# The second gate matrix: loaded right behind the first, split by ScalarE between the embedding copies

**Trace summary.** The page is one execution under the profiler, slowest core; times in us unless marked ns, Lnnn a source line. Parts: engine busy times, 40 slices in busy tenths (PEclk is TensorE's granted clock), DMA queues, the critical chain, the costliest instruction groups (busy, mean ns, idle before and its releaser), DMA issues.

```text
span 1138.4 us, 14825 instructions
## 1 busy us (share of the span) xinstructions
PE 975.3 (86%) x5700; PEld 655.7 (58%) x5700; DVE 459.3 (40%) x855; ACT 318.2 (28%) x570; POOL 237.9 (21%) x333
## 2 busy tenths in 40 slices
PE   7999983998889788897999988893797978877798
PEld 6886872554444344576868566783553534443376
DVE  3458645111111111874369967646121111111583
ACT  3422211221222122413261354421221212222521
POOL 1011113242323221153000000012342322221135
PEclk9999995998999999898999999996799999999989
DMA  9544029999999997545322300109999999999601
GB/s 348 188 130 171 38 92 382 370 379 401 370 396 385 400 402 302 222 130 197 111 74 75 111 1 1 56 37 366 332 385 388 390 379 390 385 394 399 251 39 55
DMA packets 63003, 282.39 MB, mean 248 GB/s; under 512 B 16096, under 2 KB 19296, under 8 KB 46304
## 3 DMA queue, kind: packets, MB, share of 16 engines
q1 hardware_dynamic: 45200, 254.85, 58.1%
q0 software_dynamic: 11424, 21.00, 5.6%
q10 hardware_dynamic: 6320, 5.71, 1.5%
HBM read 275.23 MB, written 23.07 MB: 262 GB/s over the span
## 4 chain that ended last, share of the span: by engine, by line
PE 60%; DMA 27%; DVE 8%; ACT 2%; issue 2%; POOL 1%; SPq 0%; POOLq 0%; DVEq 0%; ACTq 0%
DMA wa<-in_e_w_in 25%; PE ps L1195 11%; PE ps L1083 9%; PE ps L1084 9%; PE ps L1085 9%; PE ps L1209 5%; PE ps L1062 2%; PE ps L1187 2%; PE ps L1036 2%; PE ps L1069 1%; PE ps L1180 1%; PE ps L978 1%; PE ps L1015 1%; PE ps L1003 1%; PE ps L995 1%
## 5 line engine op out<-in xcount | busy, mean ns | idle before, releaser
L1195 PE MATMUL ps<-wa,XT 128*64 128x256 f32 x1920 | 242.3, 410 | 68.6 <-DMA wa<-in_e_w_in 66.3
L1195 PEld LDWEIGHTS ps<-wa,XT 128*64 128x64 f32 x1920 | 146.9, 148 | 183.9 <-DMA wa<-in_e_w_in 79.5
L1594 DVE TENSOR_TENSOR XT<-XT,ps 128x128 f32<-128x128 f32 x64 | 18.4, 287 | 369.7 <-ACT XT L872 369.7
L1209 PE MATMUL ps<-wb,XT 128*64 128x512 f32 x480 | 115.8, 604 | 0.0
L591 POOL TENSOR_TENSOR scale<-scale,minus_half 128x1 f32<-128x1 f32 x20 | 30.5, 1525 | 368.7 <-DVE scale L1527 368.7
L868 ACT ACTIVATE XT<-ps 128x256 f32<-128x256 f32 x64 | 24.5, 383 | 280.3 <-PE ps L1195 280.3
L1085 PE MATMUL ps<-wb_r,XT_r 128*128 128x512 f32 x256 | 101.6, 397 | 0.0
L1597 DVE COPY B<-ps 64x512 f32<-64x512 f32 x64 | 44.4, 694 | 77.0 <-PE ps L1209 77.0
L1519 DVE TENSOR_TENSOR wa_r<-wa,wb_r 128x1024 fp32r<-128x1024 f32 x56 | 66.2, 1218 | 17.4 <-ACT wb_r L768 17.2
L634 POOL DMA_INDIRECT y_rows<-B,sts x60 | 56.2, 936 | 49.4 <-POOL sts L665 48.4
L878 ACT ACTIVATE B<-ps 64x512 f32<-64x512 f32 x64 | 37.6, 588 | 95.5 <-PE ps L1209 95.5
(11 more groups left out here) (229 smaller groups left out, 1587.9 us busy)
## 6 DMA issues: line engine op xcount, KB each, us to landing
wa<-in_e_w_in SPq DMA_DIRECT2D x60, 2048.0 KB, 27.3
wb<-in_e_w_out SPq DMA_DIRECT2D x60, 1024.0 KB, 22.4
wa<-in_ple_gw SPq DMA_DIRECT2D x4, 2048.0 KB, 18.4
wa<-y_rows SPq DMA_DIRECT2D x8, 1024.0 KB, 12.9
wa<-in_a_w_in SPq DMA_DIRECT2D x3, 2048.0 KB, 19.3
wa<-in_b_w_in SPq DMA_DIRECT2D x3, 2048.0 KB, 8.1
wa<-in_a_w_out SPq DMA_DIRECT2D x2, 2048.0 KB, 8.3
C<-in_e_w_in SPq DMA_DIRECT2D x4, 1024.0 KB, 9.8
```

The costliest lines, as they stand in the source:

```text
L1195: last = mm(ps[n * BLK:(n + 1) * BLK, 2 + k, 0:FF], XGT[k][:, c, :], tile[:, c, n * FF:(n + 1) * FF], start=(c == 0), stop=(c == KD - 1))
L1209: last = mm(ps[n * BLK:(n + 1) * BLK, 4 + 2 * k + n, :], HT[k][:, c, :], tile[:, c, n * BANK:(n + 1) * BANK], start=(c == 0), stop=(c == 1))
```

**Starting point.**

| what | value |
|---|---|
| median of 3 runs | 1139.85 us (1139.65 to 1144.9) |
| the profiled execution's own time / its span | 1140.18 us / 1138.4 us |
| TensorE busy | 975.3 us (86%) |
| VectorE busy | 459.3 us (40%) |
| ScalarE busy | 318.2 us (28%) |
| GpSimd busy | 237.9 us (21%) |
| DMA rate in slices 7 to 15 of 40 (experts of layer 0) | 370 to 403 GB/s, last one 302 |
| mean granted TensorE clock | 0.939 of full speed |

**Reference program.**

```python
for i in range(DEPTH):
    ...
    x = _layer_norm(ALPHA * x + mix, ln1_g[i], ln1_b[i])
    ffn = hier_moe(x, r_wg[i], r_bg[i], r_we[i], r_be[i], e_w_in[i], e_w_out[i])
    x = _layer_norm(ALPHA * x + ffn, ln2_g[i], ln2_b[i])
    x = x + (p[i] @ ple_w[i]) * jax.nn.sigmoid(x @ ple_gw[i] + ple_gb[i])
```

**Change tried.** The load of the second gate half is issued right behind the first one, ahead of the wait for `moe_done` and of all rows of `y_rows`. ScalarE makes the high parts of that half one by one behind every second copy of the embeddings' products; before, it made two of them ahead of the first tile's high part and two behind it. VectorE's order is as it was. It is the same in both layers.

```diff
@@ sync engine (issues the loads)
                 sp.dma_start(PIN, p[l, 0].rearrange("(i p) n -> p i n", p=P)).then_inc(ple_in, 16)
                 sp.dma_start(PLW, ple_w[l].rearrange(FLAT, p=P)).then_inc(ple_in, 16)
-                load_wa(WA_GW[l], half(ple_gw[l], 0))
+                for n in range(NB):
+                    load_wa(WA_GW[l] + n, half(ple_gw[l], n))
...
                 for i in range(NT):
                     sp.dma_start(RR[l][i], y_view[i * P:(i + 1) * P]).then_inc(rr_full[i], 16)
-                    if i == 0:
-                        load_wa(WA_GW[l] + 1, half(ple_gw[l], 1))
@@ scalar engine
                 for q in range(NT * NB):
                     i, n = q // NB, q % NB
                     copy_job(PP[:, i, n * BANK:(n + 1) * BANK], "pp", l, i, n)
+                    if q % 2:
+                        weights_high("g", l, 1, (q // 2,))
...
                 name = "x2a" if l == 0 else "x2b"
-                weights_high("g", l, 1, range(PARTS // 2))
                 turned_high(name, 0, "g")
-                weights_high("g", l, 1, range(PARTS // 2, PARTS))
```

**Effect.** About level: a run takes 0.40% more time than it did.

The changed kernel takes 1145.36 us (median of 17 runs, 1142.12 to 1151.21) against 1141.28 us of the kernel before in the same pool of runs (17 runs, 1138.89 to 1145.08). The medians differ by 4.1 us. The ratio taken over all the runs is 1.0040, 95% interval 1.0028 to 1.0051: slower by 4.6 us (3.2 to 5.8), or 0.4%.

What follows compares the result with a forecast made beforehand. Bound by the serial stretch from last scatter to first gate product, then VectorE's pace. +0.9 - 0.4 us in layer 0 and +0.6 in layer 1 make +1.1, taken as +0.7: 1140.5 us, range 1138 to 1143.5.

Steps and rivals of the forecast that it cites:

- The price of the last scatter: Last scatter of each layer, ahead of the read-back: stays at 3.5 us, having already run beside the first half's load.
- its rival: Last scatter shares DMA engines with a load: 8.7 us, read-back up to 5.2 us later per layer, 1150 us; given little.
- The queue term: Rows of tile 0 land behind the second gate half; combine starts 0.9 us later in layer 0, 0.6 in layer 1.
- The 0.4 us taken off the sum: Read-back in both layers may have lost time to the load behind it before: +0.7 us taken instead of +1.1.
- ScalarE's 0.4 us: Layer 0, tile 0: without VectorE's 0.87 us wait for ScalarE, the token's low part starts 0.4 us earlier; layer 1 nothing.
- The high parts moved ahead delay no product: ScalarE's high parts of the second gate half fill gaps between copies and delay no product; no time counted.
- nothing waits for the rows of tiles 1 to 3: Read-back behind tile 0: these rows come earlier, but nothing waits for them; no time counted.

**Why the prediction was wrong.**

The prediction said 1140.5 us, 1138 to 1143.5, no change. Measured were 1145.4 us, a ratio of 1.0040 (1.0028 to 1.0051). Slower by 4.6 us is still within half a per cent, which it had given 0.93, but the time lies above the range, and the main term of its sum was the wrong one.

**Main cause.** The early load of the second gate half is still running when the last expert's output rows are scattered. The scatter then lands after 5.5 us instead of 3.05 (layer 1), and the read-back of the rows of tile 0, the combine and the first gate product all wait for it, once in each of the two layers. GpSimd itself is as fast as before: the scatter instruction takes it 0.9 us in both kernels. With the load moved alone, ScalarE as before, the kernel had the same ratio, 1.0043 (1.0024 to 1.0063). With everything changed but 7/8 of the first half's load left out, so that the traffic ends earlier, it had 1.0005 (0.9990 to 1.0019).

**The price of the last scatter: the step that failed.** The prediction left the scatter at 3.5 us because "the last scatters already ran beside the first half's load". The rows of the kernel before show otherwise (stretch, length, busy time of PE, PEld, DVE, ACT and POOL, granted clock, DMA share, GB/s); first before, then the changed kernel:

```profile
448.00:450.00 2.00, 1.71 (x8) 0.29 (x4) 0.86 (x2) 0.83 (x2) 0.41 (x1) 1.00 0.25 96
```

```profile
448.00:450.00 2.00, 2.00 (x10) 0.59 (x10) 0.41 (x2) 0.40 (x2) 0.00 (x0) 1.00 1.03 385
```

Before, the load traffic was nearly over. In the half microsecond behind the issue of the last scatter, at 451.31, 6 load packets ran, and none beyond 2 us. In the changed kernel 77 ran in the first half microsecond, 0.76 MB of load was left, and some of it went on beyond the scatter's last packet, which ended at 5.1 us. The prediction did name as its rival that the last scatter would share the DMA engines with a load. That mechanism was right; it was priced at 5.2 us per layer, taken from the scatters under streaming experts, and given too small a chance. The measured price is +2.54 and +2.43 us to the issue of the rows.

**The queue term: wrong kind.** The main term of the sum was that the rows of tile 0 queue behind the second half and are used 0.9 and 0.6 us later. They did not queue: from issue to use they took 4.96 and 5.16 us against 4.98 and 5.10 before, because the longer scatter delayed their issue until that load was nearly through. When the same load was put right ahead of the rows, behind the last scatter, they took 10.0 us and the ratio was 1.0123: that is the queue term at full size, and the changed kernel has none of it. The rate used for it was off as well: the second half landed 6.1 and 6.2 us behind the first, not 5.4. The 0.4 us taken off the sum, for a read-back freed of the load behind it, did not come either: 4.96 and 5.16 us are no shorter than 4.98 and 5.10.

**ScalarE's 0.4 us.** The prediction took 0.4 us off layer 0, as VectorE would no longer wait for ScalarE's high parts. That is right where nothing else is in the way. With the first half's load cut, the low part of layer 0's first tile began 18.40 us after the embeddings' products began (452.39 to 470.79), and 18.76 before (452.43 to 471.19). In the changed kernel the wait for ScalarE is gone too, but the loss on tile 0's transposes, told next, is larger than this gain.

**Slack and clock, not counted.** Before, the normalized tile 0 was ready at 467.92 and 1078.25, and TensorE transposed it only at 468.67 and 1078.75, 2.2 us behind its last embedding product. (With only ScalarE's order changed the tile had long been ready, and TensorE's gap was 2.25 us as well.) So 0.4 to 0.6 us of the delay cost nothing. Against it, the eight transposes ran slower; before, then the changed kernel:

```profile
468.67 1.07 PE L1062 MATMUL ps<-ident,X 128*128 128x128 f32 x8 [2.24 <-DVE X L1531]
```

```profile
472.30 1.94 PE L1061 MATMUL ps<-ident,X 128*128 128x128 f32 x8 [4.12 <-DVE X L1530]
```

They took 1.94 us instead of 1.07 in layer 0 and 1.86 instead of 1.06 in layer 1, at a granted clock of 0.50 and 0.52 (1.2 GHz is 0.5). TensorE had then stood idle 4.12 us instead of 2.24. For layer 0, +2.5 of scatter, -0.6 of slack, +0.9 for slower transposes and -0.4 of ScalarE's wait make +2.4, as measured. For layer 1, +2.5 to the use of the rows, -0.4 of slack and +0.8 for slower transposes make +2.9, as measured. Together that is 5.3 us in the one profiled execution, against 4.6 us by the ratio over all runs.

**"The high parts moved ahead delay no product": right.** TensorE's 32 embedding matmuls take 14.00 us before and after, though ScalarE waited 1.20 us for the second half between its copies. Rightly foreseen too was that nothing waits for the rows of tiles 1 to 3.

Here is the clock in layer 0 (stretch, length, then busy time of PE, PEld, DVE, ACT and POOL, granted clock, DMA share, GB/s), before and then after:

```profile
471.00:476.00 5.00, 3.53 (x8) 2.81 (x9) 4.90 (x6) 2.97 (x3) 0.00 (x0) 0.50 0.34 134
476.00:481.00 5.00, 5.00 (x25) 4.16 (x24) 4.42 (x7) 0.00 (x0) 1.52 (x1) 0.88 0.01 3
```

```profile
471.00:476.00 5.00, 1.94 (x8) 1.57 (x8) 4.13 (x4) 1.70 (x2) 0.00 (x0) 0.53 0.09 37
476.00:481.00 5.00, 4.38 (x10) 3.47 (x11) 4.86 (x8) 0.60 (x1) 0.10 (x1) 0.50 0.00 0
481.00:486.00 5.00, 5.00 (x26) 4.19 (x25) 4.49 (x4) 0.00 (x0) 1.43 (x1) 0.95 0.01 3
```

The first products run at half clock until 481.5 instead of 477.2. Counted from the first gate product on (472.47 and 476.62), that is 4.7 us before and 4.9 in the changed kernel, so it costs nothing further: from tile 0's low part on, both kernels keep the same distance to the end of the layer.

What stays open is which DMA engines carry the late rows. The packet records don't name the engine. That the late rows sit on the engines still busy with load is argued from the timing, not shown.

**What to carry to other kernels.**

A load that is issued early "because the queue is idle there" is not free if something that is waited for crosses the same DMA engines at that time, even from another queue. Look up, at the moment of the last small transfer before a join, how many load packets are in flight, not what the average or an earlier transfer had beside it. A prefetch must either have ended by then or be held back until the join; a smaller one that still runs costs nearly the same. Here 1 MB loaded early instead of 2, with 0.23 MB instead of 0.76 still to run behind the last scatter, gave a ratio of 1.0036 against 1.0040. A load that is held back goes behind what is waited for and not right ahead of it: put ahead of the rows of tile 0, the same load gave 1.0123.

**What the runs showed of the hardware.**

- The last scatter of a layer (up to 64 rows of 4 KB; the last two write 67 rows together) landed after 3.05 us when 0.04 MB of load was left behind its issue, and after 5.3 to 6.1 us when 0.2 to 0.8 MB was left. It is not slowed evenly: the largest group of rows goes at 1.5 to 2 us in either case, and 4 to 13 rows of layer 0 go 2 to 3 us later. The Trainium skill, DMA: Bandwidth & Descriptors, section "Queues, rings and completion order", states that each DMA engine alternates between the queues that have work for it, packet by packet. The trace agrees as far as it goes: rows and load packets run in the same half microseconds. How long one row waits behind load on its engine no run here shows. The section "Why a DMA increments its semaphore by 16 and not by 1" adds that a DMA's engines finish independently and each reports by itself. The trace agrees: in layer 1 the last row packet ended at 2.6 us and the scatter landed at 3.05 before, and these were 5.1 and 5.5 us in the changed kernel.
- The end of a big load is ragged. Before, the rate fell from 336 GB/s at 445 us to 76 at 449, and the half landed only at 453.3; in the changed kernel 13% of the DMA engines' time, about two engines of 16, was busy at 458 to 460 us. The landing of this load can't be worked out from its bytes over the full rate.
- The late rows cost the same with 0.23 MB or 0.76 MB of load left beside them in layer 0 (6.55 us to the next issue against 6.81) and with 0.24 or 0.56 MB in layer 1 (6.87 against 6.77). In both kernels load packets run until 4.4 us behind the issue or longer.
- After 4.1 us of idle time instead of 2.2, TensorE's eight transposes ran at the lower granted clock (1.2 GHz) and took 1.94 us instead of 1.07. The same showed with the load moved alone (1.94 us in both layers).
